# Block-diagonal 64-wide triangular inverses, and state products by pairs of heads

## The edit

The inverse works on the two diagonal 64x64 blocks of each head alone, stored as `[128, 4, 64]`, rows 0 to 63 for the upper block and 64 to 127 for the lower. A product of levels 1 to 5 is eight 64x64x64 products, alternately in the upper left and lower right quarter of the array, instead of four of 128x128x128. The transposes become products by a 64-wide identity. Level 6 joins the two blocks: it uses the off-diagonal block `low`, and four products at each step. ScalarE then copies the diagonal blocks into the full 128x128 inverse (new event `inv_diag`), VectorE clears one quarter and writes the other. From level 2 on, `keep_busy` gives one unread product instead of two. In `run_state` the products for the state and for the output are issued by pairs of heads, whose results lie in opposite halves of the partitions.

```diff
-                         ("blk", 128), ("attmask", 512), ("levels", 6 * 64), ("level0T", 128), ("lower", 128),
-                         ("upper", 128)])
+                         ("blk", 128), ("attmask", 512), ("levels", 5 * 32), ("level0T", 64), ("lower", 64),
+                         ("ident64", 64), ("upper", 128)])
...
-    rw_inv = [region("rw_inva", S_FREE + 4096, [P, 3, MH, P]), region("rw_invb", CV_AT, [P, 3, MH, P])]
+    rw_inv = [region("rw_inva", S_FREE + 4096, [P, 5, MH, HD]), region("rw_invb", CV_AT, [P, 5, MH, HD])]
...
+    def hb64(j):
+        return bank[j][:, 0:MH * HD].rearrange("p (h n) -> p h n", h=MH)
...
         def inverse(l, c):
-            L, Tm, Z = (rw_inv[c % 2][:, j] for j in range(3))
-            Q = rw_Q[c // 2][:, c % 2]
+            L, Tm, Z, Q, low = (rw_inv[c % 2][:, j] for j in range(5))
             b0, b1 = 2 * (c % 2), 2 * (c % 2) + 1
+            def each(b, lhs, rhs, halves=(0, 64)):
+                for h in range(MH):
+                    for s in halves:
+                        m = pe.matmul(bank[b][s:s + 64, h * HD:(h + 1) * HD], lhs[s:s + 64, h, :], rhs[s:s + 64, h, :],
+                                      start=True, stop=True)
+                return m
...
             for lv in range(1, RW_LEVELS):
                 if lv > 1:
-                    keep_busy(b1, 2)
+                    keep_busy(b1, 1)
                 pe.wait_ge(DVE.sem, DVE.at("inv_q", l, c, lv - 1))
-                for h in range(MH):
-                    x = pe.matmul(bank[b0][:, h * P:(h + 1) * P], L[:, h, :], Q[:, h, :], start=True, stop=True)
+                last = lv == RW_LEVELS - 1
+                if last:
+                    for h in range(MH):
+                        x = pe.matmul(bank[b0][0:64, h * HD:(h + 1) * HD], low[64:P, h, :], Q[64:P, h, :],
+                                      start=True, stop=True)
+                else:
+                    x = each(b0, L, Q)
                 x.then_inc(PE.sem, PE.tick("inv_z", l, c, lv))
                 for h in range(MH):
-                    x = pe.transpose(bank[b1][:, h * P:(h + 1) * P], Q[:, h, :], ident)
+                    for s in (0,) if last else (0, 64):
+                        x = pe.matmul(bank[b1][s:s + 64, h * HD:(h + 1) * HD], Q[s:s + 64, h, :],
+                                      k_("ident64")[s:s + 64, :], start=True, stop=True)
                 x.then_inc(PE.sem, PE.tick("inv_t", l, c, lv))
                 yield
                 pe.wait_ge(DVE.sem, DVE.at("inv_z", l, c, lv))
                 pe.wait_ge(ACT.sem, ACT.at("inv_t", l, c, lv))
-                for h in range(MH):
-                    x = pe.matmul(bank[b0][:, h * P:(h + 1) * P], Tm[:, h, :], Z[:, h, :], start=True, stop=True)
-                x.then_inc(PE.sem, PE.tick("inv_q", l, c, lv))
+                each(b0, Tm, Z, (0,) if last else (0, 64)).then_inc(PE.sem, PE.tick("inv_q", l, c, lv))
                 yield
...
             pe.wait_ge(DVE.sem, DVE.at("rw_w", l, c))
+            pe.wait_ge(ACT.sem, ACT.at("inv_diag", l, c))
             for h in range(MH):
                 m = pe.matmul(bank[3][:, 256 + 64 * h:320 + 64 * h], Q[:, h, :], rw_W[:, 64 * h:64 * h + 64],
                               start=True, stop=True)
             m.then_inc(PE.sem, PE.tick("rw_u", l, c))
             yield
+            def to_x(h):
+                pr = 64 * (h % 2)
+                return bank[4 + h % 2][pr:pr + 64, 64 * (h // 2):64 * (h // 2) + 64]
+            def to_y(h):
+                pr = 64 * (h % 2)
+                return bank[6 + h % 2][pr:pr + 64, (h // 2) * P:(h // 2 + 1) * P]
+            heads = ((0, 1), (2, 3))
+            for hh in heads if c < 3 else ():
+                for h in hh:
+                    pe.matmul(to_x(h), nat(1, h), nat(2, h), start=True, stop=False)
+                if hh == heads[0]:
+                    pe.wait_ge(DVE.sem, DVE.at("rw_u", l, c))
+                for h in hh:
+                    m = pe.matmul(to_x(h), nat(0, h), rw_U[:, 64 * h:64 * h + 64], start=False, stop=True)
...
             if c < 3:
-                for h in range(MH):
+                m.then_inc(PE.sem, PE.tick("rw_x", l, c))
+            for hh in heads:
+                for h in hh if c else ():
                     pr = 64 * (h % 2)
-                    o = bank[4 + h % 2][pr:pr + 64, 64 * (h // 2):64 * (h // 2) + 64]
-                    pe.matmul(o, nat(1, h), nat(2, h), start=True, stop=False)
-                    if h == 0:
-                        pe.wait_ge(DVE.sem, DVE.at("rw_u", l, c))
-                    m = pe.matmul(o, nat(0, h), rw_U[:, 64 * h:64 * h + 64], start=False, stop=True)
-                m.then_inc(PE.sem, PE.tick("rw_x", l, c))
-            for h in range(MH):
-                pr = 64 * (h % 2)
-                o = bank[6 + h % 2][pr:pr + 64, (h // 2) * P:(h // 2 + 1) * P]
-                if c:
-                    pe.matmul(o, rw_X[pr:pr + 64, h // 2, :], hs(r_, h, c), start=True, stop=False)
-                pe.matmul(o, nat(2, h), M[:, 2, h, :], start=c == 0, stop=False)
-                if h == 0:
+                    pe.matmul(to_y(h), rw_X[pr:pr + 64, h // 2, :], hs(r_, h, c), start=True, stop=False)
+                for h in hh:
+                    pe.matmul(to_y(h), nat(2, h), M[:, 2, h, :], start=c == 0, stop=False)
+                if hh == heads[0]:
                     pe.wait_ge(DVE.sem, DVE.at("rw_u", l, c))
-                m = pe.matmul(o, rw_U[:, 64 * h:64 * h + 64], M[:, 1, h, :], start=False, stop=True)
+                for h in hh:
+                    m = pe.matmul(to_y(h), rw_U[:, 64 * h:64 * h + 64], M[:, 1, h, :], start=False, stop=True)
             m.then_inc(PE.sem, PE.tick("rw_y", l, c))
...
         def inverse(l, c):
-            Tm, b1 = rw_inv[c % 2][:, 1], 2 * (c % 2) + 1
+            Tm, Q, b1 = rw_inv[c % 2][:, 1], rw_inv[c % 2][:, 3], 2 * (c % 2) + 1
             yield
             yield
             for lv in range(1, RW_LEVELS):
                 yield
                 act.wait_ge(PE.sem, PE.at("inv_t", l, c, lv))
-                to, of = (Tm, hb(b1)) if lv == 1 else (half(t, 1 << lv - 1, 0) for t in (Tm, hb(b1)))
+                to, of = Tm, hb64(b1)
+                if lv > 1:
+                    to, of = (half(t, 1 << lv - 1, 0) for t in (to, of))
+                if lv == RW_LEVELS - 1:
+                    to, of = to[0:64], of[0:64]
                 act.copy(to, of).then_inc(ACT.sem, ACT.tick("inv_t", l, c, lv))
                 yield
+                if lv == RW_LEVELS - 1:
+                    for s in (0, 64):
+                        act.copy(rw_Q[c // 2][s:s + 64, c % 2, :, s:s + 64], Q[s:s + 64]).then_inc(
+                            ACT.sem, ACT.tick(*(("inv_diag", l, c) if s else ())))
                 yield
...
         def inverse(l, c):
-            L, Z = rw_inv[c % 2][:, 0], rw_inv[c % 2][:, 2]
-            Q = rw_Q[c // 2][:, c % 2]
-            b0 = 2 * (c % 2)
+            L, Z, Q, low = (rw_inv[c % 2][:, j] for j in (0, 2, 3, 4))
+            full, b0 = rw_Q[c // 2][:, c % 2], 2 * (c % 2)
             yield
             v.wait_ge(PE.sem, PE.at("inv_a", l, c))
+            if c >= 2:
+                v.wait_ge(ACT.sem, ACT.at("inv_diag", l, c - 2))
             for x in range(2):
-                v.tensor_tensor(odd_even(Q, x), hb(b0 + x)[:, 2:4], wide(k_("level0T"), 2), ALU.mult).then_inc(
+                for s in (0, 64):
+                    r = slice(s, s + 64)
+                    v.tensor_tensor(odd_even(Q, x)[r], hb(b0 + x)[r, 2:4, r], k_("level0T")[r].unsqueeze(1).broadcast_to(
+                        [64, 2, HD]), ALU.mult).then_inc(DVE.sem, DVE.tick())
+            v.wait_ge(DVE.sem, DVE.n)
+            v.tensor_tensor(Q, Q, k_("ident64").unsqueeze(1).broadcast_to([P, MH, HD]), ALU.add).then_inc(
+                DVE.sem, DVE.tick())
+            for x in range(2):
+                v.tensor_copy(odd_even(low, x)[64:P], hb(b0 + x)[64:P, 0:2, 0:64]).then_inc(
                     DVE.sem, DVE.tick())
-            v.wait_ge(DVE.sem, DVE.n)
-            v.tensor_tensor(Q, Q, wide(ident), ALU.add).then_inc(DVE.sem, DVE.tick())
             for x in range(2):
-                v.tensor_tensor(odd_even(L, x), hb(b0 + x)[:, 0:2], wide(k_("lower"), 2), ALU.mult).then_inc(
-                    DVE.sem, DVE.tick(*(("inv_q", l, c, 0) if x else ())))
+                for s in (0, 64):
+                    r = slice(s, s + 64)
+                    v.tensor_tensor(odd_even(L, x)[r], hb(b0 + x)[r, 0:2, r], k_("lower")[r].unsqueeze(1).broadcast_to(
+                        [64, 2, HD]), ALU.mult).then_inc(DVE.sem, DVE.tick(*(("inv_q", l, c, 0) if x and s else ())))
...
             v.memset(Z, 0.0).then_inc(DVE.sem, DVE.tick("inv_clear", l, c, 0))
+            v.memset(full[64:P, :, 0:64], 0.0).then_inc(DVE.sem, DVE.tick())
             yield
             for lv in range(1, RW_LEVELS):
-                w = 1 << lv
-                yield
```

(34 more changed lines are left out.)

## The program it belongs to

```python
def first_block(x, c, ...):
    for l in range(DEPTH):                      # DEPTH = 2
        h = h + 0.5 * (1.0 + gt1) * swiglu(hn, w_ffn1_in[l], w_ffn1_out[l])
        proj = hn @ w_mix_in[l]
        p_att, p_rwkv, p_conv = jnp.split(proj, [...], axis=-1)
        y_att = sliding_window_sink_attention(p_att, ...)
        y_rwkv = rwkv7_time_mix(p_rwkv, ...)    # state S: 64 x 64 a head
        y_conv = short_conv_mix(p_conv, conv_w[l])
        mixed = jnp.concatenate([y_att, y_rwkv, y_conv], axis=-1) @ w_mix_out[l]
        h = h + (1.0 + gt2) * mixed
        h = h + 0.5 * (1.0 + gt3) * swiglu(hn, w_ffn2_in[l], w_ffn2_out[l])
```

## The kernel as it stood

| | |
|---|---|
| median of 3 runs | 4043.19 us |
| profiled execution, its time | 4032.89 us |
| its span | 4031.6 us |
| TensorE busy (PE) | 3784.3 us, 94% |
| VectorE busy (DVE) | 2331.3 us, 58% |
| ScalarE busy (ACT) | 1346.3 us, 33% |
| share of TensorE in the chain that ended last | 84% |
| mean granted TensorE clock | 0.974 |

### Profiler output for the unedited kernel

One profiled execution on the slowest core, in us unless ns is written; L12 is line 12 of the kernel. 1 busy time (PEld: TensorE's weight loads), 2 busy tenths in 40 slices (PEclk: granted clock), 3 DMA queues, 4 the chain that ended last, 5 costly groups with the idle time before them and its releaser, 6 DMA issues.

```text
span 4031.6 us, 46750 instructions
## 1 busy us (share of the span) xinstructions
PE 3784.3 (94%) x19092; PEld 3125.3 (78%) x19092; DVE 2331.3 (58%) x3901; ACT 1346.3 (33%) x2182; POOL 86.2 (2%) x124
## 2 busy tenths in 40 slices
PE   4999988999999999989999999988999999999998
PEld 3888777778878887777788787677888877677886
DVE  5656565487766565664876567546333356665434
ACT  3322443232242224432322432535112234354222
POOL 0000000000000000000000000000000000000000
PEclk8999998899999999999999999999999999999999
DMA  6665220256646652202555222011222212212332
GB/s 228 193 198 167 83 57 1 68 157 198 194 143 199 193 175 87 63 1 63 177 175 165 68 69 79 1 42 42 63 63 63 63 42 74 73 32 69 95 98 84
DMA packets 570837, 414.23 MB, mean 103 GB/s; under 512 B 10848, under 2 KB 535392, under 8 KB 569856
## 3 DMA queue, kind: packets, MB, share of 16 engines
q1 hardware_dynamic: 531680, 269.52, 23.1%
q0 software_dynamic: 32640, 125.84, 9.2%
q10 hardware_dynamic: 6304, 15.89, 1.1%
HBM read 407.95 MB, written 2.10 MB: 102 GB/s over the span
## 4 chain that ended last, share of the span: by engine, by line
PE 84%; DVE 9%; ACT 4%; DMA 2%; issue 1%; DVEq 0%; ACTq 0%
PE bank L469 25%; PE bank L471 24%; PE bank L470 24%; PE bank L919 1%; DVE WL L1616 1%; PE bank L642 1%; PE bank L831 1%; PE bank L633 1%; DVE OUT L2060 1%; PE bank L889 1%; DVE XC L2062 1%; DVE CA L2104 1%; PE bank L502 1%; DVE ada_dump L1634 1%; DVE WT L2249 1%
## 5 line engine op out<-in xcount | busy, mean ns | idle before, releaser
L469 PE MATMUL bank<-H1H,WH 128*128 128x512 f32 x1856 | 740.5, 399 | 59.0 <-DVE WL L1616 28.9
L1616 DVE TENSOR_TENSOR WL<-stage,WH 128x1024 fp32r<-128x1024 f32 (+1 forms) x518 | 623.2, 1204 | 246.0 <-ACT WH L1012 244.8
L471 PE MATMUL bank<-H1H,WL 128*128 128x512 f32 x1856 | 728.8, 393 | 0.0
L470 PE MATMUL bank<-H1L,WH 128*128 128x512 f32 x1856 | 728.6, 393 | 0.0
L1012 ACT CAST WH<-stage 128x1024 fp32r<-128x1024 f32 (+1 forms) x518 | 534.5, 1033 | 556.3 <-DMA stage<-in_w_mlp 250.4
L469 PE MATMUL bank<-HH,WH 128*128 128x512 f32 (+1 forms) x1584 | 563.0, 355 | 33.4 <-DVE HL L1685 16.0
L470 PE MATMUL bank<-HL,WH 128*128 128x512 f32 (+1 forms) x1584 | 559.0, 353 | 0.0
L471 PE MATMUL bank<-HH,WL 128*128 128x512 f32 (+1 forms) x1584 | 558.5, 353 | 0.0
L470 PE MATMUL bank<-GL,WH 128*128 128x512 f32 (+1 forms) x1472 | 545.9, 371 | 0.0
L469 PE MATMUL bank<-GH,WH 128*128 128x512 f32 (+1 forms) x1472 | 545.7, 371 | 0.0
L471 PE MATMUL bank<-GH,WL 128*128 128x512 f32 (+1 forms) x1472 | 545.5, 371 | 0.0
(11 more groups left out here) (374 smaller groups left out, 3766.1 us busy)
## 6 DMA issues: line engine op xcount, KB each, us to landing
ada_w<-in_w_ada POOLq DMA_DIRECT2D x120, 1024.0 KB, 5.5
stage<-in_w_ffn_in SPq DMA_DIRECT2D x176, 512.0 KB, 3.8
stage<-in_w_mlp SPq DMA_DIRECT2D x128, 512.0 KB, 3.8
stage<-in_w_ffn_out SPq DMA_DIRECT2D x64, 512.0 KB, 4.2
stage<-in_w_in SPq DMA_DIRECT2D x46, 512.0 KB, 3.6
stage<-in_w_mix_in SPq DMA_DIRECT2D x40, 512.0 KB, 3.6
stage<-in_w_ffn_out SPq DMA_DIRECT2D x32, 384.0 KB, 3.3
stage<-in_w_mix_out SPq DMA_DIRECT2D x16, 512.0 KB, 4.1
```

Source lines behind the costliest of these rows:

```text
L469: pe.matmul(out, WH[:, s, k, :], hi[:, k, t0:t0 + nt], start=first and k == ks[0], stop=False)
L470: pe.matmul(out, WH[:, s, k, :], lo[:, k, t0:t0 + nt], start=False, stop=False)
L471: m = pe.matmul(out, WL[:, s, k, :], hi[:, k, t0:t0 + nt], start=False, stop=last and k == ks[-1])
L1616: v.tensor_tensor(WL[:, s, 0:kt], stage[:, s, 0:kt], WH[:, s, 0:kt].bitcast(F32), ALU.subtract).then_inc(DVE.sem, DVE.tick("w_lo", u))
```

## Measured

Run time went down by 0.84%.

The changed kernel took 4008.02 us, median of five runs (4007.57 to 4012.25), beside 4040.63 us for the kernel before (4031.84 to 4050.91). The ratio is 0.9916 with a 95% interval of 0.9899 to 0.9934: faster by 0.8%, 32.6 us by the medians.

The account below looks back on a forecast made before the run. TensorE was taken to bound the inverses (busy 18.89 of 20 us), VectorE the starts of chunks (14.92 of 20). Savings of 22 us from inverses and about 8 from pairing heads, together about 30, gave 4013 us, range 3990 to 4036.

Parts of the forecast that it names:

- the pairs: Run through the chunks: pairing heads saves 24 records of 40 ns a chunk, about 8 us over eight chunks.
- the inverses: Levels of the 64-wide inverse: 0.65 us less at each of 48, 31 us of TensorE time, 22 us showing.
- changes of shape: Tile-shape changes beside unread products and attention take back part of 0.9 us saved a level, leaving 0.65.
- About 7 in 10: Share of the inverses' 31 us TensorE saving expected to show, 22 us, as VectorE and level latency become the limit.
- more small operations at each chunk's start: VectorE work where new chunks begin, named as helping make VectorE the limit; no size of its own.
- The danger named in the prediction: TensorE idles, its clock falls through inverses and following chunks: 40 us more than saved, 4080 us; slower had chance 0.04.

## Looking back

### Why the prediction was right in sum and wrong in its parts

**The whole.** 4013 us was predicted, in a range of 3990 to 4036; 4008.0 was measured, 32.6 us less than before where 30 were expected. The cause of the gain is less TensorE time in the mixers, in two places. The larger part is the outputs of the state: with only the pairing of heads put into the kernel before, it took 4020.0 us beside 4042.7, 22.7 less. With only the 64-wide inverses it took 4028.9, 13.8 less. The prediction had these the other way round, 8 us for the pairs and 22 for the inverses. One part was put 15 us too low and the other 8 too high. That the sum came within 5 us of the measured time is luck.

**The pairs: the term was mis-sized, and its reason was another.** The prediction took 107 ns a product record without a partner against 67 with one, and so 40 ns for each of 24 records a chunk. The 107 ns came from a row of the first chunk, where the granted clock was 0.50. At the upper clock the same row is 0.22 us for four records, 55 ns each: those products already overlapped, and the first chunk's outputs of layer 1 took 0.90 us before and 0.95 after. The gain is in the three later chunks, which start each output with a product of 64 rows from the old state. There one head took 0.36 + 0.36 + 0.22 = 0.94 us at the upper clock; now two heads take 0.36 + 0.37 + 0.22 = 0.95. The first two entries hold 0.14 us more than the third for the same columns: the price of going from one shape of tile to the other. Before, that change stood between any two heads, so they could not overlap; now both heads of a pair run inside one shape. The Trainium skill ("TensorEngine Tiling (Array Packing)", Key Properties) says that changing the tiling mode, and not just the tile, drains TensorE, and that different tiles work in parallel; the 0.14 us at each change, and the pair at the price of a head, agree.

Four heads cost 3.8 us before and 1.9 after. At the lower clock a head took 1.66 us before, and four heads 3.5 after. Over six such chunks that is 11 to 19 us. The traces of the kernels before and after show 13.3 us for the run through the chunks. With the pairs alone the trace shows only 6.7 there, since layer 1 had a clock of 0.70 in that execution and 0.87 in the one of the kernel before. If TensorE's busy time at the lower clock is counted half, its work there is 85 us in the kernels head by head and 74 in those by pairs: 11 us less, where 8 were predicted. The rest of the 22.7 is the clock in part: its mean over the kernel was 0.973 with the pairs alone and 0.969 before, medians of the runs. As the two levels differ by a factor of two, a share 2(1 - clock) of the time is at the lower one, so that is some 32 us less at the lower clock, worth 16 us at most. Where in the kernel they lie is not shown.

**The inverses: TensorE's saving was near, a little low.** The step from 128-wide to 64-wide products was to take a level of one chain from 2.77 to 1.87 us, and changes of shape were to give back some 0.25; it measured 2.08 at the upper clock, and 0.69 x 48 = 33 us stand against the 31 of the prediction. What was given back is mostly the unread product, 0.42 us and not 0.22 between two groups of small ones. Records of 64 columns alternating between opposite quarters took 0.47/16 = 29 ns. The stretches as a whole give more: with busy time at the lower clock counted half, TensorE's work fell from 195 to 155 us, by 40.

**The share that shows was wrong.** "About 7 in 10" of the saving, 22 us, should have shown. Of the 40 us of work, 24.4 are left as shorter busy time of TensorE in the stretches of the inverses, since the clock fell there, and the stretches became 5.1 us shorter. The reason is not slack: with 27 us of unread products put back the kernel was 24.9 us slower, and with VectorE's row maximum cut by 9.3 us those stretches were 9.2 us shorter. So most of the time on either engine counts. What the prediction had as a half-sentence, "more small operations at each chunk's start", was a large term: VectorE's set-up of a chunk grew from 2.54 to 4.32 us, eight times 1.8 = 14 us, and in layer 0 TensorE waited 11.4 us for its last operation where it had waited 4.2. When the first products were made as compact 64x64 blocks, so that VectorE needed four operations fewer a chunk, the stretches shrank from 238.1 to 224.1 us, by 14, of which some 5 may be the clock that rose with it. So of a gain that the stretches could have shown, the change's own set-up took 9 to 14 us back, by one trace of each kernel.

**The clock.** The danger named in the prediction, TensorE falling to its lower level for want of work, did happen in part. In these stretches the granted clock was 0.88 and 0.86, and 0.86 and 0.88 with the new inverses alone, but 0.99 and 0.96 before and 0.99 and 0.97 with the pairs alone. If c is the granted clock, a share 2(1 - c) of the stretch was at the lower level: 62 us over both layers after, 12 before. TensorE was busy 44 of the first and 13 of the second. At the lower clock its products take twice as long (0.43 us for the four records that took 0.22), so this fall made its busy time 16 us longer. That is as large as the set-up's term; of the 27 us of products added to TensorE three quarters showed, and by that share it is some 12 us of the stretches, an estimate. The prediction had this as the way to a slower end at 4080 us; it was a loss inside a gain. Where the fall comes from stays open: filling the two gaps at the start of a layer's inverses with unread products put it off by some 6 us, brought the 62 us down to 35 and gave nothing in the kernel's time (4013.2 us against 4008.0), with the added products in it. Its price was not measured by itself.

**What stays open.** The medians show some 11 us more than the two traces do, and 22.7 against 8 with the pairs alone. The kernel before had a mean clock of 0.974 in its profiled execution and of 0.969 in the median of its runs; no trace shows where the difference lies. Whether the compact set-up makes the whole kernel faster is not shown either: 4004.9 us against 4008.0, with two of six runs at 4014 and 4016.

### What to carry to other kernels

Issue small TensorE products so that neighbours have the same tile shape and lie in different parts of the array: here a product of another shape between two heads cost 0.14 us each time and also kept the heads from overlapping. When a matrix is cut into diagonal blocks for TensorE, have TensorE deliver them so that VectorE still works on all 128 partitions in one operation; here an operation of 128 columns cost 0.29 us on 64 partitions and 0.29 on 128, and one of 256 columns on 128 partitions 0.41. Before reading a price per record from a row, read the granted clock of that very stretch.

### What the runs showed of the hardware that was not expected

- An engine busy 74% of a stretch can have little slack: 27 us of products added to TensorE in stretches of 238.1 us made them 20.3 us longer, and 9.3 us taken from VectorE made them 9.2 us shorter.
- Products of the same shape overlapped without being paired: the first chunk's 16 records of 128 columns took 0.90 us head by head and 0.95 us in pairs, 55 to 60 ns each.
- TensorE's clock fell even with the gaps in front filled: 1.00 until 574 us, then 0.52 and 0.63, with TensorE busy 3.56 of the 6 us before.
- A row maximum read from every fourth column, 256 elements instead of 1024, took VectorE 0.62 us instead of 1.22: half the time for a quarter of the elements.
